# Recurrent stage of a gated token mixer: a square on ScalarE in half of the quarters, the gelu product on VectorE, weight copies in whole rows

### What is the reference?

```python
h_lat = modulate(x, norm1_g, sh1, sc1)
z_f, z_x, z_y, z_g = split_in(h_lat @ w_in)            # 512 | 1024 | 1024 | 2048 columns
u = dwconv1d(z_x, conv_w, conv_b)                      # width 4, per channel
# for each of two directions:
r = sigmoid(u_head @ ga_w + ga_b); i = sigmoid(u_head @ gx_w + gx_b)   # 8 heads of 128
a = exp(-8 * r * softplus(-lam))
b = sqrt(1 - a**2) * (i * u)
h[t] = a[t] * h[t-1] + b[t]                            # forward, and backward
# merge
r_out = ((h_f + h_b) * gelu(z_y)) @ w_r
g_f, g_r = split(sigmoid(z_g))
x = x + g1 * ((g_f * (fourier_mix(z_f) @ w_f) + g_r * r_out) @ w_o)
# conv FFN: up-projection, 3x3 depthwise convolution, gelu-gated product, down-projection
x = x + g2 * ((gelu(gate) * val) @ w_down)
out = rms_norm(x, final_g)
```

### What was edited?

1. In steps with `w % 4` of 0 or 3 ScalarE computes the square as a second exponential, with twice the coefficient, out of the same tanh; in the other steps VectorE squares as before.
2. The gelu product moves from GpSimd to VectorE, right behind the addition of the directions.
3. The gate buffers `GR` are six instead of four; the last head's units stand in another order (`LAST_BESIDE`).
4. The bf16 copies of `w_f`, `w_r` and `w_up` are laid out by rows, and each conversion DMA moves whole or half rows instead of blocks of 256 columns; there are 48 instead of 56 of them. An up panel is then read in pieces of 256 columns of each row.
5. `WF`, `WR` and the first `YB` have places of their own and are loaded in the last step of the LRU stage; the first four up panels are loaded at the end of the merge stage.

```diff
-    wu_s = nc.dram_tensor("wu_s", [22, 128, 2048], BF16, kind="Internal").ap()
+    wu_s = nc.dram_tensor("wu_s", [128, 8, 2 * DFF], BF16, kind="Internal").ap()
...
+    GR += [Alloc(g_off + 2048 * i)(f"GR{4 + i}", [128, 512], F32) for i in range(2)]
...
+    LAST_BESIDE = ("cv cv gf gr gf gr cv cv gf gr gf gr", "gf gr gf gr gf gr gf gr", "md zy zy zy zy", "zy zy zy zy")
...
+    def on_act(g):
+        return g // 2 % 4 in (0, 3)
...
+        def decay_square(g):
+            h, di, d, oi, hf = segment(g)
+            r_ = LSET[g % 3][0]
+            q.wait_ge("l_exp", g + 1)
+            e.activation(out=r_[:], in_=r_[:], func=AF.Exp, bias=cneg[:, d, h:h + 1], scale=cneg[:, d, h:h + 1]).then_inc(*inc("l_aa2"))
...
         def root(g):
             r_ = LSET[g % 3][0]
-            q.wait_ge("l_aa", g + 1)
+            if on_act(g):
+                q.wait_ge("l_aa2", squares(g) + 1)
+            else:
+                q.wait_ge("l_aa", g - squares(g) + 1)
...
-            q.wait_ge(f"gst{n % 4}", 16 * (n // 4))
+            q.wait_ge(f"gst{n % 6}", 16 * (n // 6))
...
             decay(2 * w)
+            if on_act(2 * w):
+                decay_square(2 * w)
...
             e.tensor_tensor(out=LH1[:, t0:t0 + TH], in0=LH1[:, t0:t0 + TH], in1=LHB[:], op=ALU.add).then_inc(*inc("l_hs"))
+            evicted(q, "zy", h, 2 * oi + 1)
+            q.wait_ge("l_hs", 4 * h + oi + 1)
+            e.tensor_tensor(out=GTL[:, t0:t0 + TH], in0=GTL[:, t0:t0 + TH], in1=LH1[:, t0:t0 + TH], op=ALU.mult).then_inc(*inc("l_ro"))
...
-            if w < 32:
+            if w < 32 and not on_act(2 * w):
                 square(2 * w)
...
-            elif n < 22:
-                e.dma_start(out=wu_s[n].rearrange("p (kc c) -> p kc c", c=256), in_=wu_v[n]).then_inc(*inc("cv_wu", 16))
+            elif n < 26:
+                kc, cs = (n - 10) // 2, slice((n - 10) % 2 * DFF, (n - 10) % 2 * DFF + DFF)
+                e.dma_start(out=wu_s[:, kc, cs], in_=wu_v[:, kc, cs]).then_inc(*inc("cv_wu", 16))
...
-                    product(h - 1, pos)
...
+            if w == 31:
+                computed(q, "gf", 7, 7)
+                computed(q, "gr", 7, 7)
+                computed(q, "zy", 7, 3)
+                q.wait_ge("cv_w3", 160)
+                q.wait_ge("y_st", 64)
+                e.dma_start(out=WF[:], in_=wf_s).then_inc(*inc("wf_in", 16))
+                e.dma_start(out=YB[0][:], in_=y_s[0]).then_inc(*inc("yb0", 16))
+                for m in range(4):
+                    e.dma_start(out=WR[:, 2 * m:2 * m + 2, :], in_=wr_s[:, 2 * m:2 * m + 2, :]).then_inc(*inc(f"wr_in{m}", 16))
...
+        q.wait_ge("b_mm", 2 * NSTEP)
+        q.wait_ge("cv_wu", 256)
+        for i in range(4):
+            e.dma_start(out=RG[i][:].rearrange("p (kc c) -> p kc c", c=256), in_=wu_s[:, :, (i % 2 * 11 + i // 2) * 256:(i % 2 * 11 + i // 2 + 1) * 256]).then_inc(*inc(f"w{i}", 16))
...
-            e.dma_start(out=RG[slot][:], in_=wu_s[wi * 11 + cp]).then_inc(*inc(f"w{slot}", 16))
+            e.dma_start(out=WUP[slot], in_=wu_s[:, :, (wi * 11 + cp) * 256:(wi * 11 + cp + 1) * 256]).then_inc(*inc(f"w{slot}", 16))
```

More of the change, by code:

```diff
@@ L84, in build_program @@
     row_s = nc.dram_tensor("row_s", [2, D], F32, kind="Internal").ap()
-    wf_s = nc.dram_tensor("wf_s", [4, 128, 1024], BF16, kind="Internal").ap()
-    wr_s = nc.dram_tensor("wr_s", [4, 128, 2048], BF16, kind="Internal").ap()
+    wf_s = nc.dram_tensor("wf_s", [128, 4, 1024], BF16, kind="Internal").ap()
+    wr_s = nc.dram_tensor("wr_s", [128, 8, 1024], BF16, kind="Internal").ap()
     wo_s = nc.dram_tensor("wo_s", [4, 128, 2048], BF16, kind="Internal").ap()
-    wu_s = nc.dram_tensor("wu_s", [22, 128, 2048], BF16, kind="Internal").ap()
+    wu_s = nc.dram_tensor("wu_s", [128, 8, 2 * DFF], BF16, kind="Internal").ap()
     wd_s = nc.dram_tensor("wd_s", [2, 128, 22, 512], BF16, kind="Internal").ap()
@@ L479, in dve_a @@
             keep(n)
-    wf_v = wf_d.rearrange("(kc p) (m c) -> m p kc c", p=128, c=256)
-    wr_v = wr_d.rearrange("(kc p) (m c) -> m p kc c", p=128, c=256)
+    wf_v = wf_d.rearrange("(kc p) c -> p kc c", p=128)
+    wr_v = wr_d.rearrange("(kc p) c -> p kc c", p=128)
     wo_v = wo_d.rearrange("(q kc p) n -> q p kc n", p=128, kc=2)
-    wu_v = wu_d.rearrange("(kc p) (m c) -> m p kc c", p=128, c=256)
+    wu_v = wu_d.rearrange("(kc p) c -> p kc c", p=128)
     wd_v = wd_d.rearrange("(c p) (hc n) -> hc p c n", p=128, hc=2)
@@ L707, in build_program @@
          "zf_st0 zf_st1 zf_st2 c_u c_ub c_gmm c_tanh c_exp c_sq c_b c_bu c_h c_h0")
-    need("y_st row_st l_gc gst0 gst1 gst2 gst3 rst0 rst1 rst2 rst3 "
-         "l_dg l_unit l_eva l_evd l_ub l_gmm l_tanh l_exp l_aa l_sq l_b l_bu l_h l_car l_hs l_ro")
+    need("wf_in wr_in0 wr_in1 wr_in2 wr_in3 yb0 w0 w1 w2 w3")
+    al = Alloc(DYN)
+    WR = al("WR", [128, 8, 1024], BF16)
+    WF = al("WF", [128, 4, 1024], BF16)
+    YB = [al(f"YB{i}", [128, 4, 512], BF16) for i in range(2)]
+    merge_end = al.off
+    RG = [Alloc(DYN + 16384 + 4096 * i)(f"rgn{i}", [128, 2048], BF16) for i in range(4)]
+    need("y_st row_st l_gc gst0 gst1 gst2 gst3 gst4 gst5 rst0 rst1 rst2 rst3 "
+         "l_dg l_unit l_eva l_evd l_ub l_gmm l_tanh l_exp l_aa l_aa2 l_sq l_b l_bu l_h l_car l_hs l_ro")
     TH, TW, NH = 1024, 512, 4
@@ L752, in build_program @@
     for w in range(32):
-        plan(w, BESIDE[w % 4])
+        plan(w, BESIDE[w % 4] if w < 28 else LAST_BESIDE[w % 4])
     gate_no = {}
@@ L770, in zy_tile, with squares @@
         return 2 * quarters(dirs(head)[1])[k // 2] + k % 2
+    def on_act(g):
+        return g // 2 % 4 in (0, 3)
+    def squares(g):
+        return len([x for x in range(g) if on_act(x)])
     def pe_l(q):
@@ L869, in gate @@
             q.wait_ge("l_unit", u + 1)
-            q.wait_ge(f"gst{n % 4}", 16 * (n // 4))
-            e.activation(out=GR[n % 4][:], in_=ps[4 + u % 4][:], func=AF.Tanh, scale=0.5).then_inc(*inc("l_eva"))
+            q.wait_ge(f"gst{n % 6}", 16 * (n // 6))
+            e.activation(out=GR[n % 6][:], in_=ps[4 + u % 4][:], func=AF.Tanh, scale=0.5).then_inc(*inc("l_eva"))
         def gelu(head, k, u):
@@ L893, in act_l @@
             decay(2 * w + 1)
+            if on_act(2 * w + 1):
+                decay_square(2 * w + 1)
             for kind, head, k, u in units[SPLIT[1]:]:
@@ L999, in dve_l @@
                 keep(*unit)
-            if w < 32:
+            if w < 32 and not on_act(2 * w + 1):
                 square(2 * w + 1)
@@ L1019, in cast @@
             e.tensor_copy(out=LUB[:, hf * TH:(hf + 1) * TH], in_=LU[:, hf * TH:(hf + 1) * TH]).then_inc(*inc("l_ub"))
[L1021 to L1026, removed]
         def gate_weights(h):
@@ L1050, in convert @@
         def convert(n):
[L1051 to L1057, removed]
-            elif n < 22:
-                e.dma_start(out=wu_s[n].rearrange("p (kc c) -> p kc c", c=256), in_=wu_v[n]).then_inc(*inc("cv_wu", 16))
-            elif n < 44:
-                hc, m = (n - 22) // 11, (n - 22) % 11
+            if n < 2:
+                e.dma_start(out=wf_s[:, 2 * n:2 * n + 2, :], in_=wf_v[:, 2 * n:2 * n + 2, :]).then_inc(*inc("cv_w3", 16))
+            elif n < 6:
+                k = 2 * (n - 2)
+                e.dma_start(out=wr_s[:, k:k + 2, :], in_=wr_v[:, k:k + 2, :]).then_inc(*inc("cv_w3", 16))
+            elif n < 10:
+                e.dma_start(out=wo_s[n - 6].rearrange("p (kc c) -> p kc c", c=1024), in_=wo_v[n - 6]).then_inc(*inc("cv_w3", 16))
+            elif n < 26:
+                kc, cs = (n - 10) // 2, slice((n - 10) % 2 * DFF, (n - 10) % 2 * DFF + DFF)
+                e.dma_start(out=wu_s[:, kc, cs], in_=wu_v[:, kc, cs]).then_inc(*inc("cv_wu", 16))
+            elif n < 48:
+                hc, m = (n - 26) // 11, (n - 26) % 11
                 e.dma_start(out=wd_s[hc][:, 2 * m:2 * m + 2, :], in_=wd_v[hc][:, 2 * m:2 * m + 2, :]).then_inc(*inc("cv_wd", 16))
@@ L1080, in pool_l @@
                         cast(h, pos)
-                    if h > 0:
-                        product(h - 1, pos)
             if p == 1 and h + 1 < 8:
@@ L1088, in pool_l @@
                         cast(h + 1, pos)
-                    product(h, pos)
             convert(2 * w)
@@ L1113, in sp_l @@
                     evicted(q, kind, head, k)
-                    e.dma_start(out=gate_s[k, head][:, 0 if kind == "gf" else 1, :], in_=GR[n % 4][:]).then_inc(*inc(f"gst{n % 4}", 16))
+                    e.dma_start(out=gate_s[k, head][:, 0 if kind == "gf" else 1, :], in_=GR[n % 6][:]).then_inc(*inc(f"gst{n % 6}", 16))
             if p == 0 and h > 0:
@@ L1126, in sp_l @@
         result(7, 3)
+        for i in range(6):
+            q.wait_ge(f"gst{i}", 16 * len(range(i, 128, 6)))
         for i in range(4):
-            q.wait_ge(f"gst{i}", 16 * 32)
             q.wait_ge(f"rst{i}", 16 * 8)
@@ L1132, in build_program @@
     stage(pe_l, act_l, dve_l, pool_l, sp_l)
-    over("y_st row_st l_gc gst0 gst1 gst2 gst3 rst0 rst1 rst2 rst3 "
```

(44 more changed lines are left out.)

### Where does the old version spend its time?

The page is one execution under the profiler, slowest core; times in us unless marked ns, Lnnn a source line. Parts: engine busy times, 40 slices in busy tenths (PEclk is TensorE's granted clock), DMA queues, the critical chain, the costliest instruction groups (busy, mean ns, idle before and its releaser), DMA issues. The chain is left out here.

```text
span 2780.9 us, 37324 instructions; the slowest of 8 cores (2726.2 to 2780.9 us)
## 1 busy us (share of the span) xinstructions
PE 2370.3 (85%) x11736; PEld 1094.0 (39%) x11736; DVE 1368.2 (49%) x1785; ACT 1127.5 (41%) x1919; POOL 720.2 (26%) x577
## 2 busy tenths in 40 slices
PE   0784598899988854999969999998998999999896
PEld 0441333334433321455424444443443444444342
DVE  0774757887888782777712222221333222222143
ACT  0775867776777770445522222221112222222011
POOL 0000024422334210222333333331123333333022
PEclk9896899988899986999979999999999999999998
DMA  9436298999956438888633434344973434343684
GB/s 171 137 122 178 65 175 130 130 118 147 136 114 108 94 65 260 270 260 255 223 105 91 105 94 106 93 104 113 311 261 90 106 93 107 91 104 90 198 267 146
DMA packets 283342, 405.62 MB, mean 146 GB/s; under 512 B 72176, under 2 KB 204144, under 8 KB 283024
## 3 DMA queue, kind: packets, MB, share of 16 engines
q1 hardware_dynamic: 182448, 297.25, 37.7%
q0 software_dynamic: 99600, 102.85, 22.0%
q10 hardware_dynamic: 1104, 3.15, 0.4%
HBM read 285.23 MB, written 114.96 MB: 144 GB/s over the span
## 5 line engine op out<-in xcount | busy, mean ns | idle before, releaser
L1522 PE MATMUL ps<-H,rgn 128*128 128x512 bf16 (+1 forms) x3520 | 650.1, 345 | 62.5 <-ACT U L1586 26.7
L1687 POOL TENSOR_TENSOR DG<-I,FCQ 128x2048 bf16<-128x2048 bf16 x88 | 316.8, 3621 | 663.0 <-PE ps L1539 656.8
L1522 PEld LDWEIGHTS ps<-H,rgn 128*128 128x128 bf16 x3520 | 301.1, 98 | 420.9 <-issue 93.1
L1627 DVE CAST U<-ps 128x512 bf16<-128x512 f32 (+1 forms) x220 | 125.9, 597 | 550.7 <-PE ps L1522 310.1
L1586 ACT ACTIVATE U<-ps 128x512 bf16<-128x512 f32 (+1 forms) x220 | 109.9, 524 | 585.2 <-PE ps L1522 309.0
L1539 PE MATMUL ps<-UT,DG 128*128 128x512 bf16 x1408 | 324.8, 388 | 12.7 <-DMA UT<-U 12.4
L1668 DVE SCALAR_TENSOR_TENSOR P<-ps,FBQ,GTG 128x512 bf16<-128x512 f32 x176 | 132.0, 751 | 221.0 <-PE ps L1539 215.8
L1539 PEld LDWEIGHTS ps<-UT,DG 128*128 128x128 bf16 x1408 | 134.2, 98 | 183.1 <-issue 20.0
L1614 ACT ACTIVATE GTG<-ps,FBQ 128x512 f32<-128x512 f32 x176 | 120.9, 687 | 191.0 <-DVE P L1668 137.5
L1560 PE MATMUL ps<-rgn,PB 128*128 128x512 bf16 x704 | 157.8, 386 | 9.1 <-DMA rgn<-wd_s 9.1
L1560 PE MATMUL ps<-wdh,PB 128*128 128x512 bf16 x704 | 153.9, 379 | 0.0
(11 more groups left out here) (174 smaller groups left out, 3360.5 us busy)
## 6 DMA issues: line engine op xcount, KB each, us to landing
UT<-U SPq DMA_DIRECT2D x704, 70.1 KB, 2.1
gate_s<-GR SPq DMA_DIRECT2D x128, 256.0 KB, 8.8
GG<-gate_s SPq DMA_DIRECT2D x64, 512.0 KB, 6.0
rgn<-wu_s SPq DMA_DIRECT2D x44, 512.0 KB, 4.4
PB<-P SPq DMA_DIRECT2D x704, 32.0 KB, 1.9
rgn<-wd_s SPq DMA_DIRECT2D x40, 512.0 KB, 6.4
wdh<-wd_s SPq DMA_DIRECT2D x40, 512.0 KB, 6.2
XA<-x SPq DMA_DIRECT2D x8, 2048.0 KB, 10.3
```

The lines of the kernel that those rows point to most:

```text
L1522: ins = e.matmul(o, lhsT=w[:, kc, (c % 2) * 128:(c % 2) * 128 + 128], rhs=rhs, start=kc == 0, stop=kc == 7)
L1627: return e.tensor_copy(out=dst, in_=src)
L1687: e.tensor_tensor(out=DG[d % 3][:], in0=I32[:].unsqueeze(1).broadcast_to([128, 64, 32]), in1=FCQ[:, 2 * (s % 22) + wi, :].unsqueeze(2).bro ...
```

### What were the times without the change?

| | before |
|---|---|
| time, three runs (us) | 2770.18 median; 2766.84, 2770.18, 3039.99 |
| the profiled execution: its own time / its span (us) | 2782.41 / 2780.9 |
| spans of the 8 cores (us) | 2758.2, 2726.2, 2760.0, 2732.3, 2757.8, 2729.0, 2780.9, 2754.4 |
| busy, share of the span | PE 85%, DVE 49%, ACT 41%, POOL 26% |
| 500 to 600 us: PE / DVE / ACT busy, granted clock, DMA share | 87.42 / 78.84 / 74.04 us, 0.93, 1.02 |
| 800 to 900 us: the same | 84.95 / 83.44 / 74.57 us, 0.97, 0.62 |
| 1050 to 1100 us: the same | 23.92 / 12.41 / 0.00 us, 0.68, 0.91 |

### Did it help?

New time over old: 0.9852, so faster.

The changed kernel is faster than the one before by 1.5%: the ratio of their times is 0.9852, 95% interval 0.9822 to 0.9881. That is "same" by the 2% measure, and clear of noise. Two of its four runs took 2724.87 and 2726.61 us; the other two (2882.06 and 2995.96 us) fell into the slower state of this chip, in which the cores of one die get a lower clock, and are left out of the ratio.

The account below looks back on a forecast made before the run. No engine was taken as full in the recurrent stage, where VectorE and ScalarE wait for each other; TensorE bounds the FFN. Savings of 15 + 27 + 11 + 5 = 58 us gave 2712 us, range 2665 to 2752.

Parts of the forecast that it names:

- The likelier class: Whole kernel: faster by over 2%, given a chance of 0.52.
- the one at 0.44: Whole kernel: time within 2% of the kernel before, given a chance of 0.44.
- the recurrent stage 15 us: Recurrent stage: fewer waits for squares and gate buffers, given little weight, about 15 us over the stage.
- 5 for moving the last head's gates forward: End of the recurrent stage: the last head's gates move forward, which gives 5 us.
- VectorE's load: Recurrent stage: VectorE's own work rises about 1 us in each of 16 steps, unless GpSimd's 2.77 us product had slowed it.
- The price of a new product: Recurrent stage: each product VectorE gets was priced by the nearest row, the addition of the directions, at 1.73 us.
- the rate of matmuls did not depend on the DMA load: Recurrent stage: same matmul rate at DMA shares 0.62 (800 us) and 1.02 (500 us), so waits count little, about 15 us.
- 27 of the 34.9 us that TensorE waited for `WF`: Start of the merge: loading `WF` ahead saves 27 us of TensorE's 34.9 us wait; rows of r still have to come.
- 11 of the 14.5 us for the first up panel: Start of the FFN: loading the first up panel ahead saves 11 us of TensorE's 14.5 us wait.
- smaller pieces of a panel cost nothing: FFN: TensorE bounds and panels are fetched ahead, so smaller pieces of a panel cost nothing.
- The prediction's strongest rival: VectorE bounds the recurrent stage, gaining nothing or losing 10 us; boundary returns 25; about 2750 us. Within 2%: 0.44.

### Why was the prediction right, and which terms were off?

It forecast 2712 us (2665 to 2752) from a sum of 58 us; measured were 2725 us, or 41 us by the ratio. Direction and range hold. The likelier class, faster by over 2% at 0.52, did not come; the one at 0.44 did. The single terms are much less good than the sum: misses on either side largely cancelled, which is luck.

The main cause of the gain is the relief of VectorE in the 16 of 32 steps of the recurrent stage that hold the additions of the directions. The squares moved to ScalarE take work from VectorE; the product moved off GpSimd ends a blockage, in which VectorE's multiplication of the drive by `u` took 2.98 us beside GpSimd's product and 1.23 us alone. Both give time, and they do not add up. Mean length of the stage, in us, each from one profiled execution:

| | product on GpSimd | product on VectorE |
|---|---|---|
| all squares on VectorE, rest of the change made | 670.2 | 653.3 |
| half of the squares on ScalarE, rest made | 643.0 | 640.2 |
| all squares on VectorE, rest not made | 678.0 (before) | 654.9 |
| half on ScalarE, rest not made | 651.3 | not run |

The square brings 27 us by itself and 13 beside the product; the product brings 17 or 23 by itself and 3 beside the square; together they bring 30. The ratios to the kernel before agree in this: with the rest of the change made they are 0.9979 with both undone, 0.9885 with the product alone moved, 0.9897 with the squares alone and 0.9852 with both.

What TensorE waits for in the stage shows why the second move brings little (us, mean of 8 cores, rest of the change made):

| | VectorE busy | TensorE waits for VectorE's evictions | for ScalarE's |
|---|---|---|---|
| both undone | 554.8 | 52.3 | 28.2 |
| only product moved | 549.7 | 39.7 | 28.6 |
| only squares moved | 498.9 | 12.6 | 53.0 |
| both | 509.1 | 12.4 | 50.6 |

Once the squares are moved ScalarE holds TensorE up, and the product can only help VectorE. The product alone hardly changes how long VectorE is busy: it takes over 32 products and loses the blockages. Of the 17 us that the stage got shorter, VectorE was busy 5 us less and stood idle 12 us less, and TensorE waited 13 us less for its evictions. That a blocked operation early in a step holds up the evictions behind it would explain this; it is argued, as no run changes that order alone.

The lengths of a step show where the time goes (median of 7 or 8 steps, from the starts of its first exponential, one core each):

| step `w % 4` | both undone | only product moved | only squares moved | both |
|---|---|---|---|---|
| 0 | 22.5 | 21.6 | 21.3 | 21.3 |
| 1 | 19.7 | 19.2 | 18.5 | 18.5 |
| 2 | 18.9 | 18.9 | 18.9 | 18.9 |
| 3 | 21.3 | 20.8 | 19.6 | 19.6 |

The gain shows in steps 0 and 3 and in step 1 behind them, as VectorE works one step later. Once the squares are gone a median step of these cores is as short with the product on either engine: VectorE no longer sets the pace, and in the changed kernel it waits 67.4 us for roots in 500 us. The whole stage was not as short on every core: with the product back on GpSimd it took 652 us on two of them, 12 to 14 more than with both moved, and these waited 17 and 21 us for gate stores. The kernel's time goes by the slowest core, so the product may be worth more than the 3 us of the mean; the ratios (0.9897 and 0.9852) have intervals that overlap.

TensorE's clock is a rival that explains little. Before, cores 6 and 7 had a granted clock of 0.90 from 500 to 900 us and took 17 us longer in the stage than the six at 0.97. At that rate the rise from 0.97 to 1.00 is worth about 7 us (an estimate) of the 34 that those six cores gained. Whether the clock rose because of the change is open.

Point by point:

- The prediction gave the recurrent stage 15 us, plus 5 for moving the last head's gates forward; it measured 37.8 (34.9 by the medians of the cores). The mis-sized term is VectorE's load. It was reckoned to rise by 1 us in each of the 16 steps, "unless GpSimd's product had slowed it", and GpSimd's product had. The price of a new product was right, 1.73 us against 1.79 measured; but the multiplications by `u` fell by 46 us over the stage (slowest core) and the additions, which no longer ran behind a cast, by 17. VectorE's busy time in the stage fell from 556 to 509 us. The mean of 2.0 us for a multiplication over the same 128x1024 f32 that a square does in 1.22 us stood in the trace of before; the timeline would have told that it was 2.98 us beside GpSimd's product (24 of 64) and mostly 1.23 us elsewhere. With the product alone moved, in the kernel before, VectorE took on 32 products, was busy 552 us, and the stage fell by 23 us.
- The argument that the rate of matmuls did not depend on the DMA load was right for its purpose: gate buffers, conversions and the new order are worth 7.8 us together (670.2 us with only them made, 678.0 before), in part because two cores of before ran at a lower clock, while ScalarE's waits for gate buffers fell from 39.3 to 5.7 us (mean of the cores) with them. But the argument was used to discount the relief of VectorE as well, which is another matter.
- The prediction counted 27 of the 34.9 us that TensorE waited for `WF`, the first weights of the merge stage; the boundary gave back 11.8. The row of that wait did not say that half of this wait was VectorE's tail: before, on the slowest core, TensorE stopped at 1027.8, the last addition started at 1044.80 and the first matmul with `WF` at 1062.72, so only 17.9 us lay behind it. In the changed kernel 5.5 us are left there, and then the read of `r` still takes its time (8.6 us, and 8.8 before). This is the timeline of TensorE after:

```profile
998.44 1.86 PE L1247 MATMUL ps<-YB,WF 128*128 128x512 bf16 x4 [24.79 <-PEq L195]
1008.94 3.44 PE L1254 MATMUL ps<-RB,WR 128*128 128x512 bf16 x8 [8.63 <-DMA RB<-r_s]
```

  TensorE still stands idle for 24.8 us, now with `WF` in place, until the stage before has ended. A wait is put down to what came last, and is not what comes back when that is removed.
- It counted 11 of the 14.5 us for the first up panel; 3.3 came back, between the last transposition and the first up matmul. On the slowest core TensorE still stands idle for 11.3 us there, with the panel in place.
- It said that smaller pieces of a panel cost nothing, since panels are fetched ahead. The FFN got 7.5 us longer, and with the up-projection's copy in blocks again it took 1315.7 us, as before. TensorE hardly waits for a panel, but it waited 28.0 us instead of 21.1 for ScalarE's evictions there; how the panel loads delay these is not shown. The recurrent stage was 5.4 us shorter with the blocks too, in the one profiled execution of each. Without this one part the change would have been 2.3% faster (0.9768).

So 23 us too much at the boundaries and 7.5 not reckoned in the FFN stood against 18 too little in the recurrent stage. The prediction's strongest rival had VectorE as the bound with no gain in the recurrent stage, which did not come about, and boundaries that give back only 25 us; they gave 15.

### What carries over to other kernels?

When one kind of operation has two durations in a trace, look at what GpSimd does during the long ones before pricing a move: here VectorE took over 32 operations from GpSimd and was busy no longer than before. Before adding up two parts of a change, ask whether they relieve the same engine in the same steps; the second of them may be worth little, and running each alone tells. A wait names the last thing to arrive, so subtract what else was still under way, and judge a new memory layout by its later readers too, not only by its writer.

### What did the hardware show that was not expected?

- A VectorE multiplication of 128x1024 f32 took 1.23 us alone and 2.98 us beside a GpSimd product of 2.98 us. The VectorE multiply-add that began 0.24 us before the same GpSimd product took its usual 1.22 us. A GpSimd cast from f32 to bf16, with a single input, also slowed VectorE's operations with two tensors: the addition from 1.22 us to 1.99, the bf16 product from 1.23 to 1.87.
- Waits for gate stores differ between cores that run the same program: with the squares moved and four buffers, from 15 to 52 us, and the recurrent stage with them from 639 to 665 us; the four cores with waits of 39 us and more are the four with 658 us and more. The kernel's time is that of its slowest core, so the ratio gained less (0.4%) than the mean stage (26.7 us, 1.0%).
